# Input-projection weights of a hybrid decoder step: one transfer of 512 columns per piece in place of two of 256

### What does this kernel compute?

```python
def layer_forward(x, conv_prev, attend, nrm_a, w_in_l, w_gate_l, w_oa, w_ob, w_o, nrm_f, w_up_l, cw, cb, w_dn):
    h = rmsnorm(x, nrm_a)
    qa, ka, va, qd, kd, vd = project(h, w_in_l)      # u = h @ w_in, then cut into six parts of 512 columns
    oa, ob = attend(qa, ka, va, qd, kd, vd)          # the sample tokens attend to paged caches of 64 pages
    x = x + merge(h, oa, ob, w_gate_l, w_oa, w_ob, w_o)
    f, conv_new = conv_ffn(rmsnorm(x, nrm_f), conv_prev, w_up_l, cw, cb, w_dn)
    return x + f, ...
```

### What was edited?

From the third piece on, one transfer of 512 columns (1024 rows, 2 KB runs) replaces the two of 256 columns (1 KB runs). It is issued where the second of the two was, behind the last tile of a piece. The second piece, which SyncE loads, is still in two halves.

```diff
-            def load_in(n, h):
-                at = 512 * n + 256 * h
-                act.dma_start(slot8(n % 2)[:, :, 256 * h:256 * h + 256], w_in_v[:, :, at:at + 256]).then_inc(w_half[n % 2][h], 16)
+            def load_in(n):
+                act.dma_start(slot8(n % 2), w_in_v[:, :, 512 * n:512 * n + 512]).then_inc(w_half[n % 2][0], 16)
 
             def upper_in(n, q):
 
                 if n == 0:
                     act.wait_ge(w_rest if q else w_first, 16)
-                elif q % 2 == 0:
+                elif q == 0 or n == 1 and q == 2:
                     act.wait_ge(w_half[n % 2][q // 2], 16 * ((n + 1) // 2))
...
                     copy(qkvT[:, 4 * n + q, :], ps[:, q, 0:TOK]).then_inc(in_taken, 1)
                     if n < 5:
                         upper_in(n + 1, q)
-                    if n < 4 and q % 2 == 1:
-                        load_in(n + 2, q // 2)
+                if n < 4:
+                    load_in(n + 2)
```

### What did one profiled run look like?

How to read it: one execution, slowest core, us unless ns; L and a number is a source line. 1 busy time by engine, 2 the same in 40 slices (tenths; PEclk the granted TensorE clock), 3 DMA queues, 4 the chain that set the end, 5 groups by cost and what they waited for, 6 DMA issues and landing times.

```text
span 596.4 us, 11839 instructions
## 1 busy us (share of the span) xinstructions
PE 558.9 (94%) x4490; PEld 483.1 (81%) x4490; DVE 410.7 (69%) x847; ACT 260.0 (44%) x561; POOL 69.6 (12%) x168
## 2 busy tenths in 40 slices
PE   6899999899999988898998999899999999999993
PEld 4899998676675655756576899799999999999993
DVE  4653584478796786958548867878788888845432
ACT  5443533433142240412380264675777757743321
POOL 1000002612112211111100000411111211200000
PEclk9999999899999999899998999899999999999996
DMA  8499975889999999999991147044565443484402
GB/s 294 146 373 372 343 260 167 298 292 350 380 380 384 377 386 380 382 382 387 396 342 20 34 140 250 1 142 142 178 201 185 141 141 124 155 234 145 148 1 79
DMA packets 107835, 142.10 MB, mean 238 GB/s; under 512 B 13181, under 2 KB 70665, under 8 KB 107788
## 3 DMA queue, kind: packets, MB, share of 16 engines
q1 hardware_dynamic: 60124, 91.41, 43.8%
q10 hardware_dynamic: 46896, 47.71, 24.3%
q0 software_dynamic: 768, 2.36, 1.2%
HBM read 137.50 MB, written 6.32 MB: 241 GB/s over the span
## 4 chain that ended last, share of the span: by engine, by line
PE 67%; SPq 14%; DVE 7%; ACT 4%; issue 3%; DMA 2%; POOL 1%; ACTq 0%; DVEq 0%
PE ps L663 10%; PE ps L665 10%; PE ps L664 10%; PE ps L627 8%; SPq L474 7%; SPq L465 4%; PE ps L999 4%; PE ps L1001 4%; PE ps L1000 4%; SPq L457 2%; PE ps L802 2%; PE ps L838 2%; DVE arena_k L1378 2%; DMA arena_k<-in_cache_diff_k 1%; PE ps L916 1%
## 5 line engine op out<-in xcount | busy, mean ns | idle before, releaser
L663 PE MATMUL ps<-xhi,whi 128*128 128x288 f32 x288 | 85.3, 296 | 0.5 <-DVE wlo L1657 0.5
L664 PE MATMUL ps<-xlo,whi 128*128 128x288 f32 x288 | 85.0, 295 | 0.0
L665 PE MATMUL ps<-xhi,wlo 128*128 128x288 f32 x288 | 84.7, 294 | 0.0
L1378 DVE STREAM_TRANSPOSE arena_k<-arena_k 128x1024 f32<-128x1024 f32 x64 | 75.9, 1221 | 12.6 <-DMA arena_k<-in_cache_diff_k 12.6
L627 PE MATMUL ps<-hT,wbuf 128*128 128x288 f32 x256 | 67.5, 418 | 0.0
L627 PEld LDWEIGHTS ps<-hT,wbuf 128*128 128x128 f32 x256 | 48.4, 194 | 14.1 <-issue 1.6
L663 PEld LDWEIGHTS ps<-xhi,whi 128*128 128x128 f32 x288 | 54.0, 187 | 0.7 <-DVE wlo L1657 0.7
L665 PEld LDWEIGHTS ps<-xhi,wlo 128*128 128x128 f32 x288 | 54.2, 188 | 0.0
L664 PEld LDWEIGHTS ps<-xlo,whi 128*128 128x128 f32 x288 | 54.1, 188 | 0.0
L999 PE MATMUL ps<-fhi,dhi 128*128 128x288 f32 x176 | 52.5, 298 | 0.0
L1000 PE MATMUL ps<-flo,dhi 128*128 128x288 f32 x176 | 51.9, 295 | 0.0
(11 more groups left out here) (265 smaller groups left out, 1252.2 us busy)
## 6 DMA issues: line engine op xcount, KB each, us to landing
arena_k<-in_cache_moba_k SPq DMA_DIRECT2D x64, 256.0 KB, 7.2
arena_k<-in_cache_diff_k SPq DMA_DIRECT2D x64, 256.0 KB, 8.3
wbuf<-in_w_up ACTq DMA_DIRECT2D x16, 1024.0 KB, 6.5
arena_v<-in_cache_moba_v SPq DMA_DIRECT2D x56, 256.0 KB, 8.5
arena_v<-in_cache_diff_v SPq DMA_DIRECT2D x56, 256.0 KB, 9.7
wbuf<-in_w_down ACTq DMA_DIRECT2D x8, 1408.0 KB, 6.2
wbuf<-in_w_in ACTq DMA_DIRECT2D x8, 1024.0 KB, 13.4
wbuf<-in_w_gate ACTq DMA_DIRECT2D x8, 1024.0 KB, 13.1
```

What stands on the lines that cost most here:

```text
L663: mm(ps[:, q, 0:TOK], high[:, k, :], xhi[:, k, :], start=(k == 0), stop=False)
L664: mm(ps[:, q, 0:TOK], high[:, k, :], xlo[:, k, :], start=False, stop=False)
L665: last = mm(ps[:, q, 0:TOK], low[:, k, :], xhi[:, k, :], start=False, stop=(k == DT - 1))
L1378: v.transpose(keys[:, g, :], keys[:, g, :]).then_inc(k_turned, 1)
```

### How long did it take before?

| | |
|---|---|
| median of 3 runs | 596.64 us |
| the profiled execution | 598.46 us, its span 596.4 us |
| TensorE (PE) busy | 558.9 us, 94% of the span |
| VectorE (DVE) busy | 410.7 us, 69% |
| ScalarE (ACT) busy | 260.0 us, 44% |
| mean memory traffic | 241 GB/s |
| `wbuf<-in_w_in` on ScalarE's queue | 8 transfers of 1024 KB, median 13.4 us from issue to landing |

### Faster or slower?

Slower: a run takes 1.4% more time than it did.

The changed kernel takes 606.03 us (median of 4 runs, 605.41 to 607.04) against 597.71 us before (median of 4, 596.37 to 600.85): 8.3 us more, a ratio of 1.0136 with a 95% interval of 1.0108 to 1.0163. It is slower.

What follows compares the result with a forecast made beforehand. In the projection it took TensorE as without a gap and memory traffic as full at 372 GB/s. To 596.6 us it added stalls of 1.4 and 1.9 us, 3.3 together: 599.9 us, range 596.8 to 606.

Steps and rivals of the forecast that it cites:

- The limit and the direction: Projection: TensorE busy 12.00 of 12.00 us, memory traffic full at 372 GB/s; late landings stall TensorE, 3.3 us in all.
- The share of the traffic: Weights beside cache pages in the projection: from 133 GB/s, about a third, to half, 186 GB/s.
- the fixed part of a transfer: Latency of the third piece's weight transfer, issued at 31.4 us: 1.9 us, landing at about 44.6 us.
- The sum: Third piece: issue 31.4 us, landing about 44.6, cast and subtraction 1.05 and 1.22 us, first tile ready at 46.9.
- The bytes themselves: Moving a weight piece of 2.10 MB in the projection at 186 GB/s: 11.3 us.
- the forecast stall of 1.4 us: Third piece: first tile ready at 46.9 us, TensorE wants it at 45.5, so it stalls 1.4 us.
- its row: The profile row behind the latency term, taken as the smallest transfer: 1.9 us.
- The two stalls: TensorE in the projection: 1.4 us at the third piece, 1.9 us more at the fourth, none from the fifth.
- The total: Whole kernel: 599.9 us, as the 3.3 us of stalls go through to the end.
- Its alternative for the slow side: Larger packets get no larger share, both stalls grow to some 10 us together: about 607 us; no separate chance given.

Runs made afterwards that it cites:

- the first profile of the kernel before: The unchanged kernel before, as profiled before the change: 598.46 us, span 596.4 us.
- the second: The unchanged kernel before, no edit, profiled once more to see whether its start varies: 598.77 us (one run), span 596.7 us.

### Why the kernel became slower, and where the prediction fell short

**The main cause.** A piece of weights now reaches TensorE too late, because nothing of it is asked for before the last tile of the piece two back is done, and its first tile waits for all 2 MB. TensorE has about 14 us of other work between that request and the first product that needs it (32.6 to 46.8 us), but the transfer takes 15.2 us while cache pages are coming in, and cast and subtraction follow. TensorE stops for 3.47 and 0.69 us and runs twelve products at half clock behind the first stop; the projection is 6.1 us longer. With the same late request and the same 2 KB runs, but two transfers with a wait each, the kernel took 600.56 us instead of 606.03; with 2 KB runs requested as early as before it took 598.45, which is the time of the kernel before (598.12). (These two kernels multiply all tiles but the first with other weights than the reference's; the work is the same.) So the wait for the whole piece is worth 5.5 us here and the late request 2.1, while the long runs cost nothing. Once the request is late they even help: with 1 KB runs and a wait for each half the late request took 609.06 us.

**The limit and the direction.** The prediction said that TensorE had no gap in the projection, that the change takes nothing off it, and that a late landing would stop it at the third and fourth pieces and not at the fifth. That is what the trace after shows.

**The share of the traffic.** It expected weight packets as large as the page packets to raise the weights' share from a third to a half, 186 GB/s. Both queues send as many packets as each other, before (522 and 519 in 4 us) and after (398 and 399). The weights got 186 GB/s over the third piece's transfer, 198 over the fourth's and 205 in the middle of it. The Trainium skill, page "DMA: Bandwidth & Descriptors", section "Queues, rings and completion order", says that each DMA engine goes round the queues that have work and changes at packet boundaries; the equal counts agree with that, if a packet there is what the profile counts as one, a run of 1 or 2 KB here.

**The step that failed: the fixed part of a transfer.** The sum took 1.9 us for it, the issue-to-landing time of a transfer of 64 KB, the first of the program. With pages queued, the third piece's first packet came 3.4 us after the issue and the landing 0.5 us after the last packet: 3.9 us, not 1.9. For the fourth it was 3.8 and 0.5. The bytes themselves took 11.3 us, as forecast, and 10.6 for the fourth. So the third piece landed 15.2 us after its issue instead of 13.2, and these 2.0 us bring the forecast stall of 1.4 us to 3.4, next to the measured 3.47. The prediction called its row the smallest transfer, which it is not: in the same trace transfers of 0.5 to 32 KB, issued at 17 to 19 us while 349 GB/s moved, took 4.2 to 4.8 us. Before the change this start-up was hidden from the second half on, because the next half was already queued behind the one that was landing: from 35.2 to 83.8 us the weights' packets came without a break. Why the start-up is longer beside queued pages stays open.

**The second omission.** The two stalls were put at 1.4 and 1.9 us, 3.3 together; they came to 3.47 and 0.69, 4.2 together. The second is the smaller one because TensorE, held up by the first, came later to it too. Behind the long one TensorE's granted clock was 0.50 from 51 to 53 us, its products starting 0.24 us apart for 3.0 us before they were 0.13 apart again; 1.4 us for which the sum had no term.

**The total.** The prediction was 599.9 us, 3.3 over before, with a chance of 0.70 for a change within 1% and 0.28 for slower by more. The median went up by 8.3, or 1.4%, to 606.03, the very end of the stated range of 596.8 to 606. Its alternative for the slow side, 607 us, came near the number but by a mechanism that the trace denies: the larger packets did get a larger share. That the range reaches as far as the measured time is therefore luck. Of the 8.3 us the projection accounts for 6.1. The other 2 cannot be placed. The changed kernel's span is 8.8 us longer than in the first profile of the kernel before and 8.5 longer than in the second, and each comparison puts what goes beyond the projection elsewhere. Against the first it is the 1.2 us of later start and 1.5 between the page requests of the second and the third sequence (109.5 and 129.1 us before, 116.8 and 137.9 after). Against the second it is mostly the stretch from the last sequence's requests for values to the first weight cast behind the merge; but there the first profile took 80.8 us, as the changed kernel did, and the second 78.7. So the unchanged kernel's own executions differ by as much, and whether part of these 2 us belongs to the change is open.

### What carries over to other kernels?

Before two transfers are merged, ask when the first half could have been requested and when its first user needs it: the merged one starts with the later request and is usable only at its end. Where a transfer refills a buffer that is still in use, halves that go out as each half falls free also keep the queue from running empty, and with it the start-up (3.4 and 3.8 us here) out of sight. Take the fixed part of a transfer from a row under the load that the transfer will meet. Longer runs are a matter of their own: they raised the weights' share beside the busy page queue (133 to 205 GB/s), and can be had without giving up the halves, but they are worth time only where an engine was waiting for that queue.

The Trainium skill, page "DMA: Bandwidth & Descriptors", section "Rules for kernel authors", advises to issue a DMA early and wait for it late, so that its fixed cost overlaps; 598.45 us with early requests and a wait for each half, against 606.03 with a late one and a wait for the whole, agree with it.

### What did the runs show of the hardware that was not expected?

- A transfer into an empty queue got its first packet 1.1 us after the issue when no other queue was moving data (64.66 us in the changed kernel), and 3.4 and 3.8 us after it when pages were queued on the other one. With the late request in two halves of 1 KB runs it was 3.8 us as well (issue at 53.82, first packets at about 57.6 us). Traffic on the other queue does not bring this by itself: at 78.37 us in the changed kernel it was again about 1.1 us, beside 294 GB/s of other transfers. With the late request in two halves of 2 KB runs, issued at 31.50 us while the pages were starting, it was 2.5. In the changed kernel 1.40 MB of pages went by in the 3.6 us behind the issue at 47.84. Why they go first was not tried.
- With 2 KB in each weight packet the total traffic of the core between 54 and 58 us was 387 GB/s, with 1 KB 372.
- In the kernel with the late request in two halves of 1 KB runs, idle times of 1.46 and 1.41 us left TensorE's granted clock at 1.00 in the window from 46 to 58 us; behind the one of 3.51 us it was 0.83 in that from 64 to 74. In the changed kernel 3.47 us of idling was followed by the half clock told above, which of TensorE's two levels is 1.2 GHz instead of 2.4.
